# Squared-ReLU MLP: the norm factor applied as its square after the down projection, ReLU moved to ScalarE, all low parts of the up weights made by VectorE

### What does this kernel compute?

```python
def rms_norm(x, g):
    y = x * lax.rsqrt(jnp.mean(x * x, axis=-1, keepdims=True) + EPS) * g
    return y
...
        x = x + mix
        h = rms_norm(x, g_mlp[layer])
        x = x + jnp.square(jax.nn.relu(h @ w_up[layer])) @ w_down[layer]
```

### What was edited?

`ff_relu` is gone from VectorE: ScalarE now makes ReLU, square and high part, without R. Since R is positive and one number for each token, its square is multiplied in where the down results are read from PSUM (`add_scaled`: two multiplications into TMP, then an addition of TMP to X), and the root's exponent becomes -1 in the MLP norms. GpSimd no longer makes low parts; VectorE makes all seven of each pair. The last sum block of a layer's first pair gets a place of its own (SC). Several preparations are reordered: at the start of the down units the low part of unit 1's weights is made before the next pair's low parts, not after two of them.

```diff
             raw = RAW[m % 2]
-            return (raw[:, 0:KH, 0:P], SA[:], SB[:], raw[:, KH:KT, 0:P], raw[:, 0:KH, P:2 * P], raw[:, KH:KT, P:2 * P], SA[:])[j]
+            return (raw[:, 0:KH, 0:P], SA[:], SB[:], raw[:, KH:KT, 0:P], raw[:, 0:KH, P:2 * P], raw[:, KH:KT, P:2 * P],
+                    SA[:] if m % NPR else SC[:])[j]
...
-            def first_low(m):
-
-                pool.wait_ge(S["sw_high"], 7 * m + 1)
-                g.tensor_tensor(WSL[0][:], half_weights(m, 0), WSH[0][:].bitcast(F32), ALU.subtract).then_inc(S["pool_low"], 1)
...
-                    if m > 0:
-                        pool.wait_ge(S["sw_low"], 5 * m)
+                    if m % NPR > 0:
+                        pool.wait_ge(S["sw_low"], low_ready(m - 1, 6 if m % NPR > 1 else 2))
                     g.tensor_tensor(SA[:], a21, a22, ALU.add).then_inc(S["s_set"], 1)
-                    if m % NPR:
-                        first_low(m)
                     pool.wait_ge(S["s_set"], 4 * m + 1)
                     g.tensor_tensor(SB[:], SA[:], a11, ALU.subtract).then_inc(S["s_set"], 1)
                     g.tensor_tensor(a21, a11, a21, ALU.subtract).then_inc(S["s_set"], 1)
...
             def ff_square(m, n):
 
                 t, q = FF[m % 2][n], 2 * m + 2 - n
-                act.wait_ge(S["ff_relu"], q)
+                act.wait_ge(S["c_sum"], 7 * m + 7 - n)
+                A(t, t, ACT.Relu).then_inc(S["relu_squared"], 1)
+                act.wait_ge(S["relu_squared"], 2 * q - 1)
                 A(t, t, ACT.Square).then_inc(S["relu_squared"], 1)
...
-                A(r[:], r[:], ACT.Exp, scale=-0.5).then_inc(S["rms_scale"], 1)
+                A(r[:], r[:], ACT.Exp, scale=-1.0 if z % 2 else -0.5).then_inc(S["rms_scale"], 1)
...
-            def evac_add(g, i, u, more):
-                next_low(g, u, more)
-                add_x(g, i, u)
+            def add_scaled(g, i, u, n):
+
+                dve.wait_ge(S["unit_done"], g + 2)
+                for h in range(2):
+                    s = slice(h * TH, (h + 1) * TH)
+                    last = V.tensor_tensor(TMP[:, u, s], B[2 * u + h][:, 0:TH], R[:, s], ALU.mult)
+                last.then_inc(S["down_scaled"], 1)
+                dve.wait_ge(S["down_scaled"], n)
+                x = X[:, ds(i, 1), :].rearrange("p o t -> p (o t)")
+                V.tensor_tensor(x, TMP[:, u, :], x, ALU.add).then_inc(S["evac_dve"], 1)
...
-            def ff_relu(m, n):
-
-                t = FF[m % 2][n]
-                dve.wait_ge(S["c_sum"], 7 * m + 7 - n)
-                V.scalar_tensor_tensor(t, t, 0.0, R[:], ALU.max, ALU.mult).then_inc(S["ff_relu"], 1)
...
-                        evac_add(g, 0, 0, None)
-                        half_low(m, 1)
-                        half_low(m, 2)
-                        evac_add(g + 1, 1, 1, "next")
-                        half_low(m, 4)
-                        half_low(m, 5)
-                        unit_loop(dve, evac_add, g + 2, KT - 2, i0=2)
+                        if grp == 0:
+                            dve.wait_ge(S["rms_scale"], 2 + 2 * L)
+                        evac_add(L)(g, 0, 0, None)
+                        next_low(g + 1, 1, "next")
+                        for j in range(3):
+                            half_low(m, j)
+                        evac_add(L)(g + 1, 1, 1, None)
+                        for j in range(3, 6):
+                            half_low(m, j)
+                        unit_loop(dve, evac_add(L), g + 2, KT - 2, i0=2)
```

More of the change, by code:

```diff
@@ L83, in trunk @@
         WL = [place(f"WL{i}", [P, KT, P], F32R) for i in range(2)]
+        wl_addr = at[0] - KT * P * 4
         r_addr = at[0]
@@ L131, in trunk @@
         SB = place("SB", [P, KH, P], F32, sw_addr + 5 * half_w)
+        SC = place("SC", [P, KH, P], F32, wl_addr)
         hl_addr = h_addr + KT * T * 4
@@ L225, in trunk @@
              "wf_high", "wf_low", "f_copied", "f_turns", "f_biased", "f_part", "f_logf", "F_set",
-             "s_in0", "s_in1", "s_set", "sw_high", "sw_low", "pool_low", "prod_done", "c_copied", "c_sum", "ff_relu", "relu_squared",
+             "s_in0", "s_in1", "s_set", "sw_high", "sw_low", "down_scaled", "prod_done", "c_copied", "c_sum", "relu_squared",
              "ff_high", "ff_low", "out_read", "t_set", "op_high",
@@ L268, in trunk @@
         MADE = {1: 1, 2: 2, 4: 3, 6: 4}
-        POOL_LOW = {0: 1, 3: 2}
-        DVE_LOW = {1: 1, 2: 2, 4: 3, 5: 4, 6: 5}
         SUMS = [("n1t2", "n1t1", 2, 1), ("n1t1", "n1t1", 3, 1), ("n2t1", "n1t2", 4, 1), ("n2t2", "n2t1", 1, 1),
@@ L278, in low_ready @@
         def low_ready(m, j):
-            return ("pool_low", 2 * m + POOL_LOW[j]) if j in POOL_LOW else ("sw_low", 5 * m + DVE_LOW[j])
+            return 7 * m + j + 1
         def ff_part(m, name):
@@ L575, in load_pair @@
                     else:
-                        sp.wait_ge(S["sw_low"], 5 * (m - 2) + DVE_LOW[5])
-                        sp.wait_ge(S["pool_low"], 2 * (m - 1))
+                        sp.wait_ge(S["sw_low"], low_ready(m - 2, 5))
                         sp.wait_ge(S["s_set"], 4 * (m - 1))
@@ L644, in _ @@
                 pool.dma_start(lf_raw[q:q + 1, :, :], cache_fox_logf[0][ds(v, 1)]).then_inc(S["lfp_in"], 16)
-            def first_low(m):
-                pool.wait_ge(S["sw_high"], 7 * m + 1)
-                g.tensor_tensor(WSL[0][:], half_weights(m, 0), WSH[0][:].bitcast(F32), ALU.subtract).then_inc(S["pool_low"], 1)
-            def second_low(m):
-                pool.wait_ge(S["sw_high"], 7 * m + 4)
-                g.tensor_tensor(WSL[3][:], half_weights(m, 3), WSH[3][:].bitcast(F32), ALU.subtract).then_inc(S["pool_low"], 1)
             def make_sums(L):
@@ L669, in make_sums @@
                     g.tensor_tensor(a21, a11, a21, ALU.subtract).then_inc(S["s_set"], 1)
-                    if m % NPR == 0:
-                        first_low(m)
-                        second_low(m)
                     pool.wait_ge(S["s_set"], 4 * m + 2)
-                    pool.wait_ge(S["sw_low"], 5 * m + DVE_LOW[1])
-                    g.tensor_tensor(SA[:], a12, SB[:], ALU.subtract).then_inc(S["s_set"], 1)
                     if m % NPR:
-                        second_low(m)
+                        pool.wait_ge(S["sw_low"], low_ready(m, 1))
+                    else:
+                        pool.wait_ge(S["norm_low"], low_count(1 + 2 * L, KT - 1) + 1)
+                    g.tensor_tensor(half_weights(m, 6), a12, SB[:], ALU.subtract).then_inc(S["s_set"], 1)
             for L in range(2):
@@ L790, in body @@
                     A(G2[:, k, 0:2, :], x, ACT.Copy, scale=gain).then_inc(S["norm_high"], 1)
+                    if i < KT - 2:
+                        next_high(g + 1, 1 - u, "next")
                     if i < KT - 1:
@@ L844, in ff_square @@
                 t, q = FF[m % 2][n], 2 * m + 2 - n
-                act.wait_ge(S["ff_relu"], q)
+                act.wait_ge(S["c_sum"], 7 * m + 7 - n)
+                A(t, t, ACT.Relu).then_inc(S["relu_squared"], 1)
+                act.wait_ge(S["relu_squared"], 2 * q - 1)
                 A(t, t, ACT.Square).then_inc(S["relu_squared"], 1)
-                act.wait_ge(S["relu_squared"], q)
+                act.wait_ge(S["relu_squared"], 2 * q)
                 A(ffH[:, pair_tile(m, n), :], t, ACT.Copy).then_inc(S["ff_high"], 1)
@@ L855, in up_pairs @@
                         half_high(m, 6)
-                        half_high(m + 1, 0)
-                        root(1 + 2 * L)
-                        for j in range(1, 3):
+                        for j in range(3):
                             half_high(m + 1, j)
@@ L862, in up_pairs @@
                             half_high(m + 1, j)
+                        root(1 + 2 * L)
                         continue
@@ L1182, in _ @@
                             half_high(NPR * L, j)
-                    lift_parts(1 + 2 * L)(G_OUT[L] + i, i, i % 2, "next" if 2 < i < KT - 1 else None)
+                    lift_parts(1 + 2 * L)(G_OUT[L] + i, i, i % 2, "next" if 2 < i < KH + 1 else None)
                 g = G_MLP[L]
@@ L1188, in _ @@
                         m = NPR * L + PPG * (grp + 1)
-                        for j in range(3):
-                            half_high(m, j)
                         only_high(g + 1, 1, 1, "next")
-                        for j in range(3, 6):
+                        for j in range(6):
                             half_high(m, j)
@@ L1246, in add_x, with evac_add, body @@
                 last.then_inc(S["evac_dve"], 1)
-            def evac_add(g, i, u, more):
-                next_low(g, u, more)
-                add_x(g, i, u)
+            def add_scaled(g, i, u, n):
[7 more added lines that the diff above has]
+                V.tensor_tensor(x, TMP[:, u, :], x, ALU.add).then_inc(S["evac_dve"], 1)
+            def evac_add(L):
+                def body(g, i, u, more):
+                    next_low(g, u, more)
+                    add_scaled(g, i, u, g - G_MLP[L] + (FG * KT * L + 1))
```

(32 more changed lines are left out.)

### What did one profiled run look like?

How to read it: one execution, slowest core, us unless ns; L and a number is a source line. 1 busy time by engine, 2 the same in 40 slices (tenths; PEclk the granted TensorE clock), 3 DMA queues, 4 the chain that set the end, 5 groups by cost and what they waited for, 6 DMA issues and landing times.

```text
span 1552.4 us, 30361 instructions
## 1 busy us (share of the span) xinstructions
PE 1462.0 (94%) x11646; PEld 1356.1 (87%) x11646; DVE 935.8 (60%) x1492; ACT 611.1 (39%) x998; POOL 365.0 (24%) x315
## 2 busy tenths in 40 slices
PE   6999998889999999999999899998998999999996
PEld 6998865569889999999999877776998999999996
DVE  5553564538873846738543366676698477484764
ACT  3211243425542524425321265665465243342442
POOL 4400100001642525424000100110145162251600
PEclk9999999989999999999999899998999999999998
DMA  7322567753322322321252456675232313223112
GB/s 180 100 72 55 164 197 233 235 159 96 108 83 81 109 68 85 92 82 55 69 164 83 134 145 189 198 222 165 84 109 82 109 55 95 91 86 108 42 55 75
DMA packets 207895, 179.17 MB, mean 115 GB/s; under 512 B 9428, under 2 KB 171800, under 8 KB 207770
## 3 DMA queue, kind: packets, MB, share of 16 engines
q1 hardware_dynamic: 204234, 172.29, 37.5%
q0 software_dynamic: 3536, 5.20, 1.1%
HBM read 170.20 MB, written 7.26 MB: 114 GB/s over the span
## 4 chain that ended last, share of the span: by engine, by line
PE 61%; DVE 16%; issue 6%; POOL 6%; ACT 5%; SPq 4%; DMA 1%; DVEq 0%; ACTq 0%; POOLq 0%
PE BP L1997 33%; DVE WSL L1326 4%; PE BP L2054 3%; PE BU L2350 3%; PE BP L2060 2%; PE BD L2054 2%; DVE WL L1218 2%; POOL WSL L649 2%; POOL SB L668 2%; PE BK L2223 2%; PE BP L2008 2%; PE BD L2329 2%; POOL SA L664 1%; PE BD L2303 1%; ACT WSH L833 1%
## 5 line engine op out<-in xcount | busy, mean ns | idle before, releaser
L751 ACT ACTIVATE WH<-WR 128x1024 fp32r<-128x1024 f32 x101 | 106.5, 1054 | 300.9 <-PE BP L1997 295.0
L1245 DVE TENSOR_TENSOR X<-BP,X 128x288 f32<-128x288 f32 (+1 forms) x156 | 63.9, 451 | 194.6 <-PE BP L1997 175.5
L1218 DVE TENSOR_TENSOR WL<-WR,WH 128x1024 fp32r<-128x1024 f32 x124 | 161.1, 1300 | 32.0 <-ACT WH L741 17.2
L664 POOL TENSOR_TENSOR SA<-RAW 128x512 f32<-128x512 f32 x32 | 50.2, 1569 | 537.3 <-DVE WSL L1326 340.6
L1997 PE MATMUL BP<-ffH,WH 128*128 128x288 f32 x768 | 164.9, 295 | 6.9 <-DVE WL L1218 6.9
L1997 PE MATMUL BP<-ffH,WL 128*128 128x288 f32 x768 | 163.8, 294 | 0.0
L1997 PE MATMUL BP<-ffL,WH 128*128 128x288 f32 x768 | 163.2, 293 | 0.0
L1997 PE MATMUL BP<-HH,WH 128*128 128x288 f32 x608 | 131.4, 298 | 2.9 <-DVE WL L1218 2.9
L1997 PE MATMUL BP<-HH,WL 128*128 128x288 f32 x608 | 130.0, 295 | 0.0
L1997 PE MATMUL BP<-HL,WH 128*128 128x288 f32 x608 | 129.9, 295 | 0.0
L1997 PEld LDWEIGHTS BP<-ffH,WH 128*128 128x128 f32 x768 | 122.4, 188 | 8.4 <-issue 8.3
(11 more groups left out here) (437 smaller groups left out, 3903.6 us busy)
## 6 DMA issues: line engine op xcount, KB each, us to landing
RAW<-in_w_up_dram SPq DMA_DIRECT2D x32, 1024.0 KB, 5.4
WR<-in_w_down_dram SPq DMA_DIRECT2D x64, 512.0 KB, 3.9
KR<-in_cache_fox_k_dram SPq DMA_DIRECT2D x64, 256.0 KB, 3.0
KR<-in_cache_sb_k_dram SPq DMA_DIRECT2D x64, 256.0 KB, 2.9
VR<-in_cache_fox_v_dram SPq DMA_DIRECT2D x60, 256.0 KB, 3.1
VR<-in_cache_sb_v_dram SPq DMA_DIRECT2D x60, 256.0 KB, 3.2
WR<-in_w_in_odd_dram SPq DMA_DIRECT2D x24, 512.0 KB, 4.0
WR<-in_w_in_even_dram SPq DMA_DIRECT2D x20, 512.0 KB, 4.0
```

The source lines that it names most:

```text
L664: g.tensor_tensor(SA[:], a21, a22, ALU.add).then_inc(S["s_set"], 1)
L751: A(WH[1 - u][:], WR[1 - u][:], ACT.Copy).then_inc(S["w_high"], 1)
L1218: V.tensor_tensor(WL[u][:], WR[u][:], WH[u][:].bitcast(F32), ALU.subtract).then_inc(S["w_low"], 1)
L1245: last = V.tensor_tensor(x, B[(2 * u if bank is None else bank) + h][:, 0:TH], x, ALU.add)
```

### What were the times without the change?

| what | value |
|---|---|
| profiled execution, its own time | 1554.0 us |
| its span in the trace | 1552.4 us |
| TensorE matmul busy | 1462.0 us (94%) |
| VectorE busy | 935.8 us (60%) |
| ScalarE busy | 611.1 us (39%) |
| GpSimd busy | 365.0 us (24%) |
| TensorE busy in 385 to 440 us (first group's pairs, layer 0) | 49.58 of 55.00 us |
| TensorE busy in 1150 to 1195 us (the same, layer 1) | 40.29 of 45.00 us |
| TensorE busy in 482 to 525 us (a later group) | 43.00 of 43.00 us |
| TensorE busy in 525 to 567 us (its end, and the step to its down units) | 40.66 of 42.00 us |

### Did it help?

Change in run time: +0.78%.

The changed kernel took 1569.12 us (median of five runs, 1563.14 to 1571.48) against 1555.05 us before: ratio 1.0078, 95% interval 1.0061 to 1.0095. It is slower by about 12 us, where 11 us of gain were forecast.

The account below looks back on a forecast made before the run. TensorE was taken to bound both MLPs, so only its gaps could be won: -7 - 7 + 1.6 + 1.5 = -11 us, giving 1543 us, range 1534 to 1554 us.

Parts of the forecast that it names:

- The 7 us to be won in the first group of each layer: First groups' up products: GpSimd's turns set the pace; taking out their low part wins about 7 of 10.1 us.
- The 7 us at the steps to the down units: TensorE's nine waits for a unit's low part, 9.7 us: making unit 1's low part earlier wins about 7 us.
- The tail of the last pair: End of each group's last pair: ReLU on ScalarE lengthens it by some tenths, about 1.5 us over eight groups.
- The rival, VectorE's load: VectorE, not GpSimd, paces the pairs: 0.4 us more in each of 32, 1567 us; slower by over 0.3%: chance 0.09.
- The down units' added pass: Each down unit's result: one more pass, about 0.8 us, hidden between units, showing at each layer's end, 1.6 us in all.

### Why was the prediction wrong?

**Main cause.** In the last pair of each group the change puts one operation of VectorE, the low part of the second down unit's weights, ahead of the two ffL (low parts of the activations) that the down units are about to read. That operation needs a copy that ScalarE makes only behind two chains of ReLU, square and high part. VectorE takes its operations in order, so it stood idle for 3.89 us with ffL's input partly ready, and TensorE's waits for ffL at the first down units rose from 1.0 to 12.4 us. With that one operation alone moved behind the two ffL, they fell to 2.8 us, and the time from 1569.12 to 1557.97 us (the ratio to the kernel before from 1.0078 to 1.0021): about 9 of the 12 us. The forecast has no term for this place.

That explains most of the loss, but not the missing gain: with the order mended the kernel is still about 3 us slower than before, where 11 us of gain were forecast. About 10 of those 14 us lie in the next step.

**The 7 us to be won in the first group of each layer: the step that failed first.** The forecast read GpSimd's turns, 13.5 us apart with a low part of 1.77 us inside, as the pace, and took that part off. But GpSimd was already waiting for VectorE ahead of its turns before the change (4.21 us ahead of the one at 424.06 us), and the high part of its last block had lain ready for 3.95 us before VectorE took it up. Without the low part it waits longer (6.16 us), and that turn is 12.9 us long, 0.6 us less where the forecast took 1.8 us off. The up stretches of the first groups (first up product to first down product) grew from 53.09 and 52.64 us to 57.00 and 56.97 us; 2.6 and 2.5 us of that went with the order. With the order mended, 1.3 and 1.8 us more than before remain, where 7 us less in sum were forecast. In layer 0 the waits for low parts fell from 1.9 to 0.5 us, but the two waits for VectorE's sums stayed (1.7 and 1.7 us before, 1.7 and 1.5 us after), and two new ones came: 1.5 us for the norm's sum of squares and 1.5 us for one more sum. The sum of squares comes late because GpSimd now starts the second pair's blocks 6.3 us behind the first product, not 10.4 us, beside VectorE's last addition to it, which takes 1.85 us instead of 0.76; this was read from the traces and not tested by a run of its own. With 1.7 us of GpSimd's work in each pair left out on top of the mended order, the stretch lost 1.65 us and not the 5 us that a GpSimd pace gives; with some 1.6 us of VectorE's left out, 2.4 us. A later group's up stretch is still 7.6 us shorter than that, 2.6 us of it because TensorE itself has less to do there (44.89 us busy against 47.50 us in the changed kernel). VectorE in the first groups also waits for ScalarE's weight copies, 0.95 to 1.45 us a time. How the rest divides among the three engines was not settled.

**The 7 us at the steps to the down units: right in size, by a wrong count.** The forecast took all nine waits for a unit's low part, 9.7 us, to be at the steps and counted on 7 us of them. Only six were, 6.9 us in sum, and they fell to 0.7 us. That the size came out is luck in part. The down stretches of six groups became 7.9 us shorter in sum; with the order mended, 4.7 us.

**The tail of the last pair: mis-sized.** ReLU on ScalarE was forecast to cost 1.5 us over eight groups. The up stretches of the six later groups grew by 1.7 us each, 10.3 us. The two ReLUs that stand ahead of ScalarE's weight copy are 1.4 us of its lateness, but that lateness cost as much only because VectorE waited for the copy ahead of ffL: with the order mended the waits for ffL are 1.8 us longer than before the change (2.8 against 1.0 us), close to the forecast term. That order is part of the change, though not among the lines of it shown ahead of the prediction, and the forecast looked at the reordering at the start of the down units alone.

**The rival, VectorE's load: not the cause of the loss.** The low parts moved to VectorE cost 0.4 us a pair by the forecast, and 13 us if nothing hid it. The time came out near that price by chance, and by another way: the one move in the order, which leaves VectorE's load as it is, took back 9 of the 12 us. With two of seven low parts back on GpSimd the waits for ffL stayed at 12.1 us, and the kernel became slower, 1580.78 us; with ReLU back on VectorE it took 1593.27 us. VectorE's load does matter in the pairs: with some 1.6 us less of it in each pair but a layer's first, the kernel with the order mended became about 11 us faster.

**The down units' added pass: about right.** 0.76 us an operation, hidden between units; the last groups' down units with what follows them became 2.0 us longer over both layers, against 1.6 us forecast. That measure is a loose one, since layer 0's part of it, 0.5 us, holds the whole second mixer.

### What carries over to other kernels?

When a diff moves an operation up in the queue of an engine that works in order, look at what that operation waits for, and at everything behind it that is ready earlier and that the bounding engine reads next; the cost is that wait, not the operation. An engine's turn in the chain of waits is not the pace if it is idle ahead of each turn while what it made last lies waiting for the next engine: read the idle time before its first operation, who ended it, and how soon its last result was taken up, before counting its operations as a gain. And price a queue in the order of the new program, chain by chain: 1.4 us of added work on one engine became so long a wait of another only because the two queues were crossed.

### What did the runs show of the hardware?

VectorE's operations with two inputs in SBUF took much longer beside GpSimd's here: the low part of 512 columns took 1.77 us where GpSimd's difference of 1.81 us had begun just before it, and 0.68 us with that difference left out. Two sums that read PSUM and SBUF took 0.44 us each (at 401.53 and 401.89 us in the kernel before) while GpSimd's SB ran (1.75 us from 401.01 us), as long as without it. The Trainium skill says the same in "SBUF — State Buffer", section "Who interferes with whom": a VectorE instruction with two SBUF inputs contends with a GpSimd instruction that reads SBUF, since its second input comes through a read interface that the two engines share. The trace agrees for the low parts (0.68 against 1.77 us). This is how leaving 1.7 us of GpSimd's work out of each pair could make the kernel about 11 us faster, although GpSimd had been waiting for others; that all of it came this way is not shown.
